# Ten columns of padding behind the parameters' buffer of a two-layer encoder

## The edit

`pr`, the parameters' buffer, is declared with 116 columns in place of 106, and its load writes the first 106. Ahead of `qCh` the small buffers have 24 + 2 + 2 + 106 + 3 x 64 + 48 = 374 columns of four bytes beside whole multiples of 128 columns, which is 2 x 128 + 118; with the ten it is 384 = 3 x 128. So `negmax`, `den`, `rden`, `gss`, `qCh`, `gain_rows`, `uH`, `uL` and all of `region` lie 40 bytes further on; before, those from `qCh` on began 472 bytes past a multiple of 512 bytes, after it they begin on one.

```diff
 G0, CW0, CB0, SK0, NPAR = 0, 80, 98, 104, 106
+
+ALIGN = 10
...
-        pr = sb("pr", [P, NPAR])
+        pr = sb("pr", [P, NPAR + ALIGN])
...
-                e.dma_start(pr[:], par[L]).then_inc(params_loaded, 16)
+                e.dma_start(pr[:, 0:NPAR], par[L]).then_inc(params_loaded, 16)
```

## What the kernel has to compute

```python
for l in range(DEPTH):                                   # DEPTH = 2
    g = norm_g[l]
    x = x + 0.5 * rms_norm(swiglu(rms_norm(x, g[FFN1_PRE]), ffn_w_in[l, 0], ffn_w_out[l, 0]), g[FFN1_POST])
    u = rms_norm(x, g[MIX_PRE])
    proj = u @ w_in[l]                                   # 1024 x 3072
    ...                                                  # ya: neighbourhood, yb: Hyena, yc: dilated attention
    x = x + rms_norm(y @ w_out[l], g[MIX_POST])
    xa = memory_cross_attn(rms_norm(x, g[XA_PRE]), rms_norm(mem, g[XA_MEM]), xa_wq[l], xa_wkv[l], xa_wo[l])
    x = x + rms_norm(xa, g[XA_POST])
    x = x + 0.5 * rms_norm(swiglu(rms_norm(x, g[FFN2_PRE]), ffn_w_in[l, 1], ffn_w_out[l, 1]), g[FFN2_POST])

def swiglu(x, w_in, w_out):                              # 1024 -> 2 x 2816 -> 1024
    gate, up = jnp.split(x @ w_in, 2, axis=-1)
    return (jax.nn.silu(gate) * up) @ w_out
```

## The kernel as it stood

| | |
|---|---|
| time, median of 3 | 2477.03 us (2475.92 to 2477.12) |
| the profiled execution | 2475.8 us, span 2473.9 us |
| TensorE: matmul, weight load | 2448.9 us (99%), 2390.3 us (97%) |
| VectorE, ScalarE, GpSimd | 1021.9 us (41%), 923.2 us (37%), 114.9 us (5%) |
| chain of waits, by engine | PE 97%, ACT 1%, DVE 1%, issue 1% |
| DMA | 236.39 MB, mean 96 GB/s |

### Its profile

One profiled execution on the slowest core, in us unless ns is written; L12 is line 12 of the kernel. 1 busy time (PEld: TensorE's weight loads), 2 busy tenths in 40 slices (PEclk: granted clock), 3 DMA queues, 4 the chain that ended last, 5 costly groups with the idle time before them and its releaser, 6 DMA issues.

```text
span 2473.9 us, 47010 instructions
## 1 busy us (share of the span) xinstructions
PE 2448.9 (99%) x20196; PEld 2390.3 (97%) x20196; DVE 1021.9 (41%) x1335; ACT 923.2 (37%) x1509; POOL 114.9 (5%) x185
## 2 busy tenths in 40 slices
PE   7999999999999999999999999999999999999998
PEld 7999999998999999999999999999989999999998
DVE  4232227645365443232253332275364655333322
ACT  4333215227453443332253332252274444333312
POOL 0000000420000000000000000006000000000000
PEclk9999999999999999999999999999999999999999
DMA  4333323330234132233232323232302431332322
GB/s 158 94 94 93 103 92 122 86 128 30 69 111 137 43 120 94 93 96 100 77 120 85 102 85 103 86 128 78 139 10 71 143 111 60 103 101 85 102 95 77
DMA packets 66245, 236.39 MB, mean 96 GB/s; under 512 B 8883, under 2 KB 10633, under 8 KB 65601
## 3 DMA queue, kind: packets, MB, share of 16 engines
q1 hardware_dynamic: 57600, 209.74, 26.5%
q0 software_dynamic: 8224, 24.12, 3.0%
q10 hardware_dynamic: 288, 0.59, 0.1%
HBM read 232.29 MB, written 2.12 MB: 95 GB/s over the span
## 4 chain that ended last, share of the span: by engine, by line
PE 97%; ACT 1%; DVE 1%; issue 1%; DMA 0%; SPq 0%; DVEq 0%; ACTq 0%
PE bank L330 26%; PE bank L334 26%; PE bank L332 26%; PE bank L533 3%; PE bank L384 2%; PE bank L386 2%; PE bank L385 2%; PE bank L508 2%; PE bank L604 1%; PE bank L371 1%; PE bank L463 1%; PE bank L486 1%; PE bank L658 1%; PE bank L479 0%; PE bank L546 0%
## 5 line engine op out<-in xcount | busy, mean ns | idle before, releaser
L266 DVE TENSOR_TENSOR wl<-raw,wh 128x1024 fp32r<-128x1024 f32 x392 | 483.5, 1233 | 441.6 <-ACT wh L261 439.9
L330 PE MATMUL bank<-uH,wh 128*128 128x256 f32 x3328 | 662.2, 280 | 0.0
L332 PE MATMUL bank<-uL,wh 128*128 128x256 f32 x3328 | 659.9, 279 | 0.0
L334 PE MATMUL bank<-uH,wl 128*128 128x256 f32 x3328 | 659.7, 279 | 0.0
L261 ACT ACTIVATE wh<-raw 128x1024 fp32r<-128x1024 f32 x392 | 413.0, 1054 | 601.1 <-PE bank L334 519.6
L330 PEld LDWEIGHTS bank<-uH,wh 128*128 128x128 f32 x3328 | 506.5, 188 | 2.4 <-issue 2.2
L334 PEld LDWEIGHTS bank<-uH,wl 128*128 128x128 f32 x3328 | 507.0, 188 | 0.0
L332 PEld LDWEIGHTS bank<-uL,wh 128*128 128x128 f32 x3328 | 506.8, 188 | 0.0
L1079 DVE TENSOR_TENSOR tmp<-bank,tmp 128x512 f32<-128x512 f32 x88 | 60.9, 692 | 623.5 <-PE bank L334 594.7
L330 PE MATMUL bank<-wh,hH 128*128 128x256 f32 x1408 | 281.5, 281 | 0.0
L334 PE MATMUL bank<-wh,hL 128*128 128x256 f32 x1408 | 281.1, 281 | 0.0
(11 more groups left out here) (200 smaller groups left out, 2732.2 us busy)
## 6 DMA issues: line engine op xcount, KB each, us to landing
raw<-in_w_first SPq DMA_DIRECT2D x176, 512.0 KB, 3.6
raw<-in_w_proj SPq DMA_DIRECT2D x128, 512.0 KB, 3.5
raw<-in_w_second SPq DMA_DIRECT2D x88, 512.0 KB, 3.5
gain_rows<-in_grow POOLq DMA_DIRECT2D x15, 512.0 KB, 4.9
strip<-bias_of_distance POOLq DMA_DIRECT2D x2, 2688.0 KB, 12.2
strip<-in_rpb POOLq DMA_DIRECT2D x96, 24.0 KB, 2.2
xs<-in_x SPq DMA_DIRECT2D x4, 512.0 KB, 8.8
fwd<-in_k_fwd POOLq DMA_DIRECT2D x4, 512.0 KB, 4.9
```

The source lines that it names most:

```text
L266: e.tensor_tensor(wl[u % RING][:], raw[u % RAWS][:], wh[u % RING][:].bitcast(F32), ALU.subtract).then_inc(split_ready, 1)
L330: e.matmul(b[:, c], still_h, hi[:, c], start=first and c.start == 0, stop=False)
L332: e.matmul(b[:, c], still_h, lo[:, c], start=False, stop=False)
L334: mm = e.matmul(b[:, c], still_l, hi[:, c], start=False, stop=last and c.stop == n)
```

## Measured

About level: a run takes 0.43% less time than it did.

The changed kernel takes 2466.11 us, median of nine runs (2459.67 to 2472.89), against 2477.48 us for the kernel before (2475.32 to 2481.65, nine runs): ratio 0.9957, 95% interval 0.9948 to 0.9966. It is 0.43% faster, and its runs spread over 13 us, twice as far as those of before. The profiled execution took 2472.68 us (span 2470.8 us) and is one of its slowest.

The account below looks back on a forecast made before the run. TensorE was taken as the bound, busy 99% of the span. With no offset price and at most half of two waits saved, 2477.0 less 0 to 2.7 us gave 2476.3 us, range 2468 to 2481.

Parts of the forecast that it names:

- The step that failed: FFN halves: the stage whose moving columns lie off a multiple is not slower (114.9 against 117.0 ns), so no offset price.
- The sizes read from the counts: TensorE's FFN matmuls: one issued every 114.9 ns in the first half, every 117.0 ns in the second.
- The rival that came nearest: Both FFN halves pay, for moving and stationary data; issue 1 ns shorter gives back 14 us, 2463 us; chance 0.14.
- The slower ending that was named: At the new places TensorE's reads collide with other engines' writes; one issue takes 1 ns more, 2491 us.

## Looking back

### Why the prediction was wrong

The prediction was no change: 2476.3 us, within 2468 to 2481, 0.76 for a difference under 0.2%. The kernel became 0.43% faster, 2466.11 us against 2477.48.

**What held.** TensorE sets the time: it is busy 99% of the span before and after, the chain of waits gives it 97% in both, and its longest waits stayed at 9.3, 2.8 and 2.6 us. ScalarE and VectorE gained nothing that mattered. So the whole effect had to show in the step from one matmul to the next, and it does.

**The step that failed: from "the half with the moved data moving is not the slower one" to "there is no price of the offset".** The prediction compared the first half of the FFN (activations move, weights stationary) with the second (the reverse), found about the same step in both, and concluded that the place of the buffers costs TensorE nothing. The comparison could not show that. In both halves one operand is the weights and the other the activations, so the distance between them, 32 bytes, was the same in both. What was needed was a step at another distance. One sign stood in the trace of before: from 950 to 1000 us, in a first half, the mean of 116.7 ns was made of single steps from 113 to 120 ns, so a shorter step was possible. At another distance the second halves held 113.3 ns.

**The sizes read from the counts were also rough.** From 116 and 114 matmuls of one line in 40 us the prediction took 114.9 and 117.0 ns; from start to start the trace has 116.7 and 118.3. A count in a stretch is good to one or two matmuls, which is the size of the effect.

**The address was taken from the words of the change.** They count 40 bytes and multiples of 512, and the prediction took the weights to lie on such a multiple. The program rounds buffers to 32 bytes and starts at 128 past a multiple, so the weights lie at 128 past one and the activations went from 160 to 192. With the activations really on multiples of 512 the kernel took 2504.63 us, and with the weights there as well 2522.21 us, 1.1% and 1.8% slower than before.

**The rival that came nearest.** That both halves pay, and one issue 1 ns shorter gives 2463 us, had 0.14 and the right side. The way was another: the first halves became 1.1 ns slower and the second halves 0.5 to 5.0 ns faster. That 2463 lies 3 us from the measured median is luck.

**The slower ending that was named**, moved buffers colliding with writes of other engines, did not occur. Placement can cost as much as it feared (2491 us) and more, but not by such collisions. With 88 columns of padding (2504.63 us) the steps in two stretches of first halves averaged 119.3 ns where VectorE was busy throughout the step and 119.3 ns where it was idle, and the same for ScalarE; with weights and activations all on multiples of 512 (2522.21 us) they were 120.0 ns in either case.

**The main cause, as the runs show it.** The step of TensorE's stream of 256-column matmuls, each with a weight load of its own, depends on the distance in a partition between the moving and the stationary operand, counted here by the remainders of their addresses by 512. The change took that distance from 32 to 64 bytes:

| distance, weights to activations | first halves, ns | second halves, ns |
|---|---|---|
| 0 (all on 512) | 120.0 | 120.0 |
| 384 | 118.7 or 120.0 | 118.7 |
| 32 (before) | 116.7 | 118.3 |
| 96 | not run | 117.3 |
| 64 (after) | 117.8 | 113.3 or 117.8 |

The step of 113.3 ns in the second halves is the gain: with hH, hL and what shares their region alone moved by 32 bytes, and the rest left as before, the four second halves took 20.0 us less and the kernel 2455.39 us against 2477.64. The moved uH and uL took part of it back in the changed kernel: 11,520 steps in which they move became 10.6 us longer, against 6.0 us won where they are stationary. With one second half in four at 113.3 ns this came to 3.0 us less than before, with all four to 15.8 us; the median lies between, 11.4 us below. That it is not a start on a multiple of 64 bytes is shown by shifting weights and activations together by 32 bytes: no FFN operand then begins on such a multiple, and the kernel took 2466.33 us with the same steps, 117.8 ns in first halves and 113.3 or 117.8 in second. This is the one distance that was run at two different starts.

**The spread of the changed kernel** is that of the two steps at a distance of 64 bytes. One execution had one of four second halves at 113.3 ns and took 2472.68 us; another execution of the same program had all four and took 2459.97 us. A second half is 1,056 matmuls and was 4.3 to 4.7 us shorter at the shorter step. Each second half kept nearly throughout the step that it took at its start.

**What stays open.** What decides which of the two steps a second half takes was not tried. The traces at a distance of 64 bytes show that it falls at the entry: all twelve second halves at 113.3 ns began with a step of 122 to 126 ns, and all four at 117.8 ns with one of 116 or 117 ns. With hH and hL's region alone moved all four took the shorter one in its profile. Why first halves stayed at 117.8 ns, though the distance is the same, is open too, and so is why the distance counts at all.

### What to carry to other kernels

Where TensorE is busy all the time, do not judge its step from one matmul to the next by another stage of the same kernel: two stages can pay the same price. Nor is a steady step a sign that nothing is lost: the slowest placement held 120.0 ns without scatter. What shows the price is another placement: look up the assigned addresses of the moving and the stationary operand, not the sizes in the source, and shift one of them by 32 bytes at a time. Here the placements ranged from -0.9% to +1.8% of the kernel's time, for a few bytes of padding. Move buffers one at a time, since the same shift lengthened the step of one stage and shortened that of another, and time several executions, since one placement can have two steps.

### What the runs showed that was not expected

An alignment that sounds ideal was the worst: with every TensorE operand of the FFN on a multiple of 512 bytes the step was 120.0 ns and the kernel took 2522.21 us; the best step, 113.3 ns, came at a distance of 64 bytes, with the operands at 128 and 192 or at 160 and 224 past such a multiple.

The step depends on where the moving and the stationary operand lie, though nothing else of TensorE's work changed. The Trainium skill, "SBUF — State Buffer", section "Who interferes with whom", gives TensorE two independent read ports, one for the moving operand and one for the weight load, and says that it waits on no other engine. The trace agrees that no other engine is in it (with 88 columns of padding the first halves' steps averaged 119.3 ns whether VectorE was busy or idle, and the same for ScalarE). For the independence of the two reads the measurement decides: the step ranged from 113.3 to 120.0 ns with the operands' placement alone. "TensorE: Matmul & The Clock Gate", section "Back-to-back issue gap", of the Trainium skill lists 262 cycles for an isolated step of 256 columns, which is 109 ns at 2.4 GHz as an estimate; the shortest that a long stretch showed here is 113.3 ns.

One program, unchanged, showed executions 13 us apart (2459.67 to 2472.89) at the same granted clock of 0.999, by a step that a stage takes at its start and keeps.
